# Decoder step: squares joined on VectorE, state additions ahead of the silu, third page group read by two queues

**Profiler page.** How to read it: one execution, slowest core, us unless ns; L and a number is a source line. 1 busy time by engine, 2 the same in 40 slices (tenths; PEclk the granted TensorE clock), 3 DMA queues, 4 the chain that set the end, 5 groups by cost and what they waited for, 6 DMA issues and landing times.

```text
span 1821.6 us, 35809 instructions
## 1 busy us (share of the span) xinstructions
PE 1745.4 (96%) x13948; PEld 1610.8 (88%) x13948; DVE 931.7 (51%) x1552; ACT 614.0 (34%) x1652; POOL 964.2 (53%) x1090
## 2 busy tenths in 40 slices
PE   6999999999999999999898999999999999999997
PEld 6888988999889999776676988779998999999997
DVE  6776677631864423666564632222245761563454
ACT  4355545523454200555443112321024430331231
POOL 4544434455444466220553634226676886887775
PEclk9999999999999999999999999999999999999998
DMA  4213222323132223112796365532221222222222
GB/s 161 71 47 108 96 85 70 108 64 124 48 107 97 81 94 116 47 47 69 267 306 236 106 190 190 215 125 90 82 81 60 82 87 87 81 82 82 81 82 107
DMA packets 53478, 198.50 MB, mean 109 GB/s; under 512 B 6353, under 2 KB 7378, under 8 KB 49746
## 3 DMA queue, kind: packets, MB, share of 16 engines
q1 hardware_dynamic: 41330, 132.83, 22.7%
q10 hardware_dynamic: 7200, 47.81, 7.2%
q0 software_dynamic: 4800, 15.73, 2.6%
HBM read 180.43 MB, written 15.92 MB: 108 GB/s over the span
## 4 chain that ended last, share of the span: by engine, by line
PE 81%; DVE 6%; ACT 4%; DMA 3%; issue 3%; POOL 1%; POOLq 0%; DVEq 0%; SPq 0%; ACTq 0%
PE dps L217 32%; PE dps L222 16%; PE dps L237 16%; DMA w_raw<-wstream_dram 1%; DVE cout L866 1%; PE psLE L1611 1%; DMA pages<-kv_pages_dram 1%; PE psY L602 1%; PE psY L1348 1%; ACT cs_rhs L661 1%; PE psY L1634 1%; PE psY L538 1%; PE psLE L2056 1%; PE psLE L2018 1%; PE psA L1338 1%
## 5 line engine op out<-in xcount | busy, mean ns | idle before, releaser
L2526 POOL TENSOR_TENSOR w_lo<-w_raw,w_hi 128x256 fp32r<-128x256 f32 x804 | 686.8, 886 | 16.8
L2522 POOL TENSOR_SCALAR w_hi<-w_raw 128x1024 fp32r<-128x1024 f32 x201 | 220.8, 1098 | 686.3 <-PE dps L222 395.8
L217 PE MATMUL dps<-xn_hi,w_hi 128*128 128x288 f32 x1504 | 328.4, 300 | 5.1 <-ACT cbuf L705 4.0
L217 PE MATMUL dps<-xn_lo,w_hi 128*128 128x288 f32 x1504 | 321.3, 295 | 0.0
L217 PEld LDWEIGHTS dps<-xn_hi,w_hi 128*128 128x128 f32 x1504 | 243.6, 189 | 8.0 <-issue 5.4
L217 PEld LDWEIGHTS dps<-xn_lo,w_hi 128*128 128x128 f32 x1504 | 246.5, 191 | 0.0
L222 PE MATMUL dps<-xn_hi,w_lo 128*128 128x288 f32 x1504 | 215.5, 296 | 0.0
L222 PEld LDWEIGHTS dps<-xn_hi,w_lo 128*128 128x128 f32 x1504 | 205.7, 189 | 0.0
L217 PE MATMUL dps<-y_hi,w_hi 128*128 128x288 f32 x808 | 174.7, 298 | 0.5 <-POOL w_hi L2522 0.5
L217 PE MATMUL dps<-y_lo,w_hi 128*128 128x288 f32 x808 | 171.8, 294 | 0.0
L237 PE MATMUL dps<-xn_hi,w_hi 128*128 128x288 f32 x656 | 152.0, 314 | 8.3 <-DVE xn_lo L339 4.5
(11 more groups left out here) (401 smaller groups left out, 2805.8 us busy)
## 6 DMA issues: line engine op xcount, KB each, us to landing
w_raw<-wstream_dram SPq DMA_DIRECT2D x217, 512.0 KB, 3.5
pages<-kv_pages_dram SPq DMA_DIRECT2D x68, 256.0 KB, 3.9
pages<-kv_pages_dram POOLq DMA_DIRECT2D x60, 256.0 KB, 4.1
st_in<-state_t_dram ACTq DMA_DIRECT2D x8, 1024.0 KB, 4.8
ssm_s_dram<-st_in ACTq DMA_DIRECT2D x8, 1024.0 KB, 5.4
kc<-mem_kt_dram ACTq DMA_DIRECT2D x4, 2048.0 KB, 8.4
vc<-mem_v_dram ACTq DMA_DIRECT2D x3, 2048.0 KB, 7.8
h_res<-x_t_dram ACTq DMA_DIRECT2D x1, 2304.0 KB, 8.8
```

The source lines that it names most:

```text
L217: pe.matmul(dps[:, par, b, 0:cw], w_hi[:, par, k * P:(k + 1) * P], a[:, k, c0:c0 + cw], start=(k == 0 and j == 0), stop=False)
L2522: pool.tensor_scalar(w_hi[:, par, :], w_raw[:, par, :], 1.0, 1.0, ALU.mult, ALU.mult).then_inc(w_hi_done, 1)
L2526: ins = pool.tensor_tensor(w_lo[:, par, at], w_raw[:, par, at], w_hi[:, par, at].bitcast(F32), ALU.subtract)
```

**Starting point.**

- median of 3 runs: 1826.7 us (1824.01 to 1829.18)
- profiled execution: 1823.23 us
- its span in the profile: 1821.6 us
- mean granted TensorE clock: 0.988
- TensorE matmuls busy: 1745.4 us (96%)
- VectorE busy: 931.7 us (51%)
- ScalarE busy: 614.0 us (34%)
- GpSimd busy: 964.2 us (53%)
- share of TensorE in the chain that ended last: 81%

**Computes.**

```python
def _gated_group_rmsnorm(y, z, w, out_dtype):
    g = y.astype(jnp.float32) * jax.nn.silu(z.astype(jnp.float32))
    shp = g.shape
    g = g.reshape(*shp[:-1], SSD_GROUPS, D_INNER // SSD_GROUPS)
    g = g * lax.rsqrt(jnp.mean(g * g, axis=-1, keepdims=True) + RMS_EPS)
    return (g.reshape(shp) * w.astype(jnp.float32)).astype(out_dtype)
...
def _ssd_chunked(x, dt, a, bmat, cmat, init_state, chunk):
...
    def step(s, inp):
        st, dec = inp
        return s * dec[..., None, None] + st, s
...
def _moba_sample(q, k, v, cache_k, cache_v, page_table, layer):
...
    def body(inp):
        qb, kb, vb, pt = inp
        k_past = cache_k[layer, pt].reshape(past, KV_HEADS, hd)
...
        k_mean = jnp.mean(k_past[:own_start].astype(jnp.float32).reshape(n_full, MOBA_BLOCK, KV_HEADS, hd), axis=1)
        gate = jnp.einsum("grtd,ngd->grtn", qh.astype(jnp.float32).reshape(KV_HEADS, GQA_REP, t, hd), k_mean).reshape(h, t, n_full)
        _, sel = lax.top_k(gate, topk)
```

**Change tried.** For the groups 0 to 3, 5 and 6, VectorE adds the second tile of squares to the first, and TensorE sums only the first; where no output tile follows, the sums come behind the next group's first chunk. In turns 2 to 4 VectorE's state addition comes ahead of the silu. The page numbers of the page group 3 are read early, its pages are asked for once the prompt's last value product is done (pv_full), two by each queue, and one weight tile is loaded before that wait.

```diff
--- before.py
+++ after.py
@@ -592,14 +592,21 @@
         grow = psY[:].rearrange("p (c i) -> p c i", c=CH)
         grow_s = psA[:, 0:TS]
 
+        def joined(G):
+            return G not in (OUT_GROUP, GROUPS - 1)
+
+        def squares_of(G):
+            return 1 + G + sum(joined(g) for g in range(G))
+
         def pe_gsum(pe, G):
 
-            pe.wait_ge(gsq_ready, G + 1)
+            halves = 1 if joined(G) else 2
+            pe.wait_ge(gsq_ready, squares_of(G) + (1 if joined(G) else 0))
             pe.wait_ge(y_free, G * 5 + 5)
             for c in range(CH + 1):
                 at = slice(c * P, c * P + P) if c < CH else slice(T - P, T)
-                for j in range(2):
-                    mm = pe.matmul(gsum[:, c:c + 1], xg_of(G)[:, j, at], ones[:, 0:1], start=(j == 0), stop=(j == 1))
+                for j in range(halves):
+                    mm = pe.matmul(gsum[:, c:c + 1], xg_of(G)[:, j, at], ones[:, 0:1], start=(j == 0), stop=(j == halves - 1))
             mm.then_inc(gsum_full, 1)
 
         def pe_grow(pe, G):
@@ -637,14 +644,16 @@
                         pe_round(pe, G, k - 2)
                     if k < 5:
                         pe_chunk_out(pe, G, k)
-                    else:
-                        pe_gsum(pe, G)
                     if k < 4:
                         pe_chunk(pe, G, k + 1)
+                    if k == 5 and out_tiles(G, k):
+                        pe_gsum(pe, G)
                     for m in out_tiles(G, k):
                         pe_dense(pe, MIXER_AT["out", 0, m], y_hi, y_lo, ready=counted(glo_ready, 1) if m == 0 else None)
                     if k == 5 and G < GROUPS - 1:
                         pe_chunk(pe, G + 1, 0)
+                    if k == 5 and not out_tiles(G, k):
+                        pe_gsum(pe, G)
 
 
         def act_rhs(act, G, s):
@@ -894,6 +903,12 @@
             dve.tensor_tensor(zg_of(G), yg[:], zg_of(G), ALU.mult).then_inc(gate_ready, 1)
             dve.wait_ge(gate_ready, G + 1)
 
+        def dve_squares_joined(dve, G):
+
+            dve.wait_ge(gsq_ready, squares_of(G))
+            xg = xg_of(G)
+            dve.tensor_tensor(xg[:, 0, :], xg[:, 0, :], xg[:, 1, :], ALU.add).then_inc(gsq_ready, 1)
+
         def dve_variance(dve, G):
             dve.wait_ge(gsum_full, G + 1)
             dve.tensor_scalar(gvar[:], gsum, EPS, None, ALU.add).then_inc(gvar_ready, 1)
@@ -956,11 +971,14 @@
             if inner:
                 if 1 <= k <= 4:
                     dve_conv(dve, link, N, k - 1)
-                if k >= 2:
-                    dve_silu(dve, N, k - 2)
-            if k >= 2:
+            if 2 <= k < 5:
                 dve_round(dve, G, k - 2)
+            if k >= 2 and inner:
+                dve_silu(dve, N, k - 2)
             if k == 5:
+                dve_round(dve, G, k - 2)
+                if joined(G):
+                    dve_squares_joined(dve, G)
                 dve_variance(dve, G)
 
         def dve_mixer(dve):
@@ -1531,21 +1549,31 @@
             sem(f"own_{k}") for k in ("s", "ready", "exp", "t", "tc", "pv", "done"))
         gate1_done = sem("gate1_done")
 
-        def load_pages(dma, n):
-
+        def page_numbers(dma, n):
             _, page = nc.values_load_multi_w_load_instructions(ptab[0:1, n * 4:n * 4 + 4], engines=(dma.engine,),
                                                                min_val=0, max_val=io["kv_pages"].shape[0] - 1)
+            return page
+
+        def read_pages(dma, n, page, which, landed):
+            for k in which:
+                dma.dma_start(pages[n % DEEP][:, k, :], io["kv_pages"][bass.ds(page[k], 1), :, :].rearrange("o p f -> (o p) f")).then_inc(
+                    landed, 16)
+
+        def load_pages(dma, n):
+
+            page = page_numbers(dma, n)
             if n >= DEEP:
                 dma.wait_ge(b_vused, n - DEEP + 1)
-            for k in range(4):
-                dma.dma_start(pages[n % DEEP][:, k, :], io["kv_pages"][bass.ds(page[k], 1), :, :].rearrange("o p f -> (o p) f")).then_inc(
-                    early_in if n == 1 else kv_landed[n % (2 * DEEP)], 16)
+            read_pages(dma, n, page, range(4), early_in if n == 1 else kv_landed[n % (2 * DEEP)])
 
         def pages_here(pe, n):
             if n == 1:
                 pe.wait_ge(early_in, 16 + 64)
-            else:
-                pe.wait_ge(kv_landed[n % (2 * DEEP)], (n // (2 * DEEP) + (n % (2 * DEEP) != 1)) * 64)
+                return
+            if n == 3:
+                pe.wait_ge(kv_landed[8], 32)
+            held = {1: 64, 3: 32, 8: -32}.get(n % (2 * DEEP), 0)
+            pe.wait_ge(kv_landed[n % (2 * DEEP)], (n // (2 * DEEP) + 1) * 64 - held)
 
         def sp_pages(sp):
             sp.wait_ge(sam_start, 1)
@@ -1556,17 +1584,23 @@
             sp.wait_ge(qbd_done, KT)
             load_pages(sp, 1)
             load_pages(sp, 2)
+            load_tile(sp, n_gate1 + 2)
+            page = page_numbers(sp, 3)
+            sp.wait_ge(pv_full, KT)
+            read_pages(sp, 3, page, (0, 1), kv_landed[8])
             sp.wait_ge(sam_start, 2)
-            for n in range(2, STEPS_S, 2):
-                if n > 2:
-                    load_pages(sp, n)
+            for n in range(4, STEPS_S, 2):
+                load_pages(sp, n)
                 if n % CHUNKS == 2:
                     load_tile(sp, n_gate1 + n // CHUNKS + 2)
 
         def pool_pages(pool):
             pool.wait_ge(early_in, 16)
+            page = page_numbers(pool, 3)
+            pool.wait_ge(pv_full, KT)
+            read_pages(pool, 3, page, (2, 3), kv_landed[3])
             pool.wait_ge(sam_start, 2)
-            for n in range(3, STEPS_S, 2):
+            for n in range(5, STEPS_S, 2):
                 load_pages(pool, n)
                 if n % CHUNKS == 1 and n < STEPS_S - CHUNKS:
                     split_tile(pool, n_gate1 + n // CHUNKS + 1)
```

**After the run.** Change in run time: -1.1%.

| | before | changed |
|---|---|---|
| median of 4 runs | 1827.94 us (1824.01 to 1829.6) | 1808.42 us (1802.42 to 1813.76) |
| profiled execution | 1823.23 us | 1813.76 us |
| its span | 1821.6 us | 1812.1 us |
| mean granted TensorE clock | 0.988 | 0.985 |

The ratio is 0.9891, with a 95% interval of [0.9867, 0.9914]: faster by 19.9 us at the middle, by 15.7 us at the least. The forecast was 1808.5 us.

A forecast was written before the change was run, and what follows sets the result against it. TensorE was taken to bound the kernel where the change acts, so only its work and waits counted: 7 (state additions) + 5.3 (squares) + 6 (pages) = 18.3 us, from 1826.7 to about 1808.5 us, range 1803 to 1817.

The forecast's parts named there:

- State additions ahead of the silu: Mixer, seven groups: addition freeing psLE ends before TensorE asks, removing 14 waits of 7.5 us; gives back about 7 us.
- The silu's few tenths of delay: Mixer, VectorE: the silu comes a few tenths of a us later, which nothing near the limit waits for.
- Squares joined, sums later: Mixer, six groups: ten column products instead of twenty save 7.1 us; less 1.8 us of new wait, 5.3 us kept.
- The new wait of 0.3 us a group that I charged: TensorE at the sums, against VectorE's join being ready near 142.5: 0.3 us per group, 1.8 us in all.
- Pages of group 3: Start of the samples' attention: pages land near 865.5, before TensorE asks at 866.9; wait and most slow restart go, 6 us.
- The slow restart: Score of group 3 takes 1.97 us after the wait, 1.08 elsewhere; most of this was to go, within the 6 us.
- The mixer's 12.3 us: Mixer: the forecast's 7 us from state additions and 5.3 us from squares, taken together.
- The way to end slower that I named: Mixer: held-back silu makes VectorE the limit, costing 15 us against 7 us gained, about 1835 us; chance of slower 0.01.

**Why the prediction was right, and where one term was not.**

The main cause of the measured gain is the mixer, where TensorE is the limit: it no longer waits for VectorE's state additions (9.4 us when only these were moved), and it makes half as many column sums for six groups (4.8 us when only that was changed). From the first group's variance to the last group's the mixer fell from 478.5 to 463.9 us, and from 473.3 to 460.5 us with the granted clock taken out: 12.8 us. I had forecast 12.3 us for it. The whole kernel went from 1827.94 to 1808.42 us (ratio 0.9891, [0.9867, 0.9914]) against a forecast of 1808.5 us.

**State additions ahead of the silu: forecast 7 us, measured 9.4 us.** With this alone the kernel took 0.9935 [0.9904, 0.9966] of before, and the mixer was 9.4 us shorter at equal clock. The mechanism was as forecast: in a middle turn of the changed kernel VectorE's addition starts 0.04 us behind TensorE's product (468.94 to 468.98) instead of 1.9 us behind it, and the 14 waits are gone. The size was too small because I took it from the matmuls' idle time (7.5 us in 14 waits). The weight loads in front of the same products stood idle for 10.4 us. One turn points the same way. Before, the product that waits for psLE started 0.79 us behind the one ahead of it (479.28 to 480.07), where the trace showed 0.52 us of waiting; changed, it starts 0.02 us behind it (470.92 to 470.94), so 0.77 us came back in that turn. The silu's few tenths of delay made no new wait, as forecast.

**Squares joined, sums later: forecast 5.3 us, measured 4.8 us.** With this alone the kernel took 0.9951 [0.9918, 0.9985] of before. Ten column products take 1.28 us instead of twenty in 2.39 us, 1.11 us less a group where I had 1.19. The join takes 0.75 us on VectorE (estimated 0.78). The new wait of 0.3 us a group that I charged shows as 0.2 us ahead of the products that open the next chunk; they wait for the state addition, not for the join. The sums' new place behind that chunk is a condition of the gain. With the joined sums put back to the old place, TensorE waited 1.5 us for the join in each of six groups, 9.2 us in all, and the mixer took 465.5 us at equal clock: 5.0 us more than changed, and 1.6 us more than with the state additions alone. The two parts alone add up to 14.2 us, where both together gave 12.8 us. The difference of 1.4 us is not explained; the correction for the clock is good to some 0.6 us in each mixer.

**Pages of group 3: forecast 6 us, measured 1.7 us up to its score, 0.8 us over all pages, and nothing in the time.** This term was wrong. With the page reads alone the kernel took 1.0002 [0.9979, 1.0025] of before. I expected the pages by 5 us after the value product, on the ground that both queues would issue at once. SyncE did, 0.2 us after it. GpSimd did not: its queue had the first page's address at 848.9 and the DMA was issued at 852.66, so TensorE still waited 3.35 us. The kernel before has the same gap, 862.5 to 865.85, and I had put all of the lateness of that first issue down to the page numbers and the start signal. Two runs show that the delay goes with the first DMA that GpSimd issues, and not with the landing or with shared DMA engines. With all four pages on SyncE the score of group 3 waited for nothing, and the same late issue appeared at group 5, where GpSimd now issued first, with 3.33 us of TensorE waiting. With a 32-byte DMA of GpSimd some 28 us earlier, the issue came 0.6 us after its address, the wait fell to 0.58 us, and none appeared at group 5. What GpSimd does in the time of the delay was not tried. The slow restart that I counted in these 6 us did not go either. The score itself took 1.08 us instead of 1.97 us, but the granted clock fell to 0.50 right behind it instead of under it, for as long as before; only with the small DMA, behind the short wait, it did not fall.

**The granted clock: no term in the forecast, about 5 us measured.** At equal clock the mixer and the pages explain 13.6 to 14.5 us, and the medians differ by 19.5 us, with 15.7 us as the interval's lower end. The rest goes with the granted clock. The old mixer code lost 5.2 and 12.0 us to it in two traced executions (the kernel before, and the one with the page reads alone), and took 478.5 and 484.7 us. The changed mixer code lost 3.5, 1.7 and 1.7 us in three (changed, all of group 3 on SyncE, small DMA ahead), and took 463.9, 462.4 and 462.4 us. Over whole executions the granted clock averaged 0.984 in 23 further ones of the kernel before and 0.987 in the four of the changed kernel. Time multiplied by the clock, an estimate of the time at full clock, averages 1799.1 and 1784.3 us: 14.8 us apart, which is what the stages explain. In four executions with all of group 3 on SyncE, where the mixer is the changed one, the clock was 0.987 or 0.988; in the 23 it lay between 0.980 and 0.986. What in the change keeps the clock up is not shown: the state additions alone averaged 0.984, the squares alone 0.986.

**The sum.** So the forecast total, met to 0.1 us, is in part luck. The mixer's 12.3 us stand against 12.8 us. The page term was 4 to 5 us too large, and a gain in clock that I had not thought of is about as large and makes it good.

**The way to end slower that I named** (VectorE becomes the limit in the mixer) did not show: with the additions moved alone, no wait for VectorE was left in the mixer. Its price did not follow from my own terms either. I set the 15 us that it would cost against 7 us from pages and shorter sums, but these had 6 and 7.1 us in the forecast; with 13.1 us it gives about 1829 us, not 1835.

**What to carry to other kernels.**

Where the weight loads and the matmuls of TensorE both show idle time at a wait, price the wait by the distance between the products around it, or by the weight loads' row; in this case that came nearer. An operation that moves to a helper engine is paid only if the consumer moves too: find a piece of work that is ready and put it in between. Before you share an urgent transfer between two queues, look when each has issued its first DMA, and have the slow starter issue something small while it is off the path. When two kernels differ by a per cent, put the granted clock of many executions of each beside the times before you look for the difference in the stages.

**What the runs showed of the hardware that I had not expected.**

**GpSimd's first DMA.** The first DMA that GpSimd issued in the program came 2.7 to 4.4 us behind the register operation that gave its address: 862.5 to 865.85 in the kernel before, 848.9 to 852.66 in the changed one, 864.0 to 868.35 with the squares alone, 854.3 to 856.98 with the additions alone, 867.5 to 870.51 with the page reads alone, 850.9 to 854.70 with group 3 on SyncE, 860.1 to 863.06 with the sums in their old place. After a small DMA 28 us earlier it was 0.6 us. The Trainium skill (DMA: Bandwidth & Descriptors, Specifications) puts the first byte of a transfer at about 1 us from GpSimd and about 0.6 us from SyncE; later reads agree with so small a difference (4.0 us to landing from GpSimd, 3.8 us from SyncE in the changed kernel), the first one does not, and the measurement decides.

**Two paces of TensorE at the full granted clock.** In the runs with the state additions alone and with the sums in their old place, 16 products of 288 columns took 2.29 us until about 1400 us and 2.24 us from about 1407 us in the one and 1416 us in the other, at a granted clock of 0.99 to 1.00 in both parts. Here is one line from the later part of the first of these runs, and then of the run with all of group 3 on SyncE (same code, 1420 to 1700 us; busy time, mean ns of one, idle time before):

```profile
L217 PE MATMUL dps<-xn_lo,w_hi 128*128 128x288 f32 x462 | 97.2, 292 | 0.0
```

```profile
L217 PE MATMUL dps<-xn_lo,w_hi 128*128 128x288 f32 x446 | 96.7, 298 | 0.0
```

The feed-forward stage, untouched by any run, took 359.6 us in both of these (1387.9 to 1747.5 with the additions alone) and 368.4 us in all six other traces (1395.6 to 1764.0 in the kernel before). One profiled execution in which this happens looks 9 us faster for no reason of its kernel. What sets the pace is not known. The mixers compared above all ran at 2.29 us.

**The clock after a wait.** Stretches behind the wait for group 3, in the kernel before, the changed one, and the one with the small DMA ahead (columns as in the stage tables, the clock third from the end):

```profile
872.00:875.00 3.00, 3.00 (x9) 1.39 (x10) 0.95 (x2) 0.00 (x0) 0.00 (x0) 0.50 0.86 307
860.00:863.00 3.00, 3.00 (x14) 2.98 (x14) 2.70 (x10) 1.02 (x4) 0.00 (x0) 0.50 0.30 111
850.00:900.00 50.00, 49.78 (x718) 36.59 (x719) 32.53 (x77) 22.65 (x73) 26.75 (x43) 1.00 0.89 302
```

Before, the score came behind 5.03 us of waiting, ran at a clock of 0.50 and took 1.97 us. Changed, it came behind 3.35 us, still ran at 1.00 and took 1.08 us, but then the clock fell to 0.50 all the same, about 1 us later. In both kernels 1.7 us were lost to the clock around this wait (length times one minus the clock). Behind a wait of 0.58 us the clock stayed at 1.00. So the time of the one product behind a wait does not tell what the wait cost. The Trainium skill (TensorE: Matmul & The Clock Gate, Part 1) names two levels of the clock, 1.2 and 2.4 GHz; the granted clock of 0.50 and 1.00 in these rows agrees with that.
